# A third set of modulation rows: row slices summed by VectorE, partitions by TensorE, first expert slots in another order

## The chip, the cores and the metric

The kernel runs on one core of one Trainium2 chip. The metric is the device time of one execution in microseconds (us). Before the change it is 1288.34 us, the median of 3 runs (1288.05 to 1289.07).

## The reference, cut to what matters

```python
mod = (silu(c) @ w_ada + b_ada)                # six rows of 1024 from w_ada (1024 x 6144)
shift1, scale1, gate1, shift2, scale2, gate2 = split(mod, 6)
h = rms_norm(x, norm1_g) * (1 + scale1) + shift1
x = x + gate1 * mixer(h)       # conv branch and 8 heads of differential attention, two
                               # sigmoid gates, then w_conv_out, w_attn_out and w_o
h = rms_norm(x, norm2_g) * (1 + scale2) + shift2
x = x + gate2 * moe(h)         # top 4 of 32 experts for each of 256 tokens; each expert has
                               # w_up (1024 x 2048) and w_down (1024 x 1024), all float32
```

The six modulation rows are three sets of two: (shift1, scale1), (gate1, shift2) and (scale2, gate2). The change is about the third. scale2 is first needed when the router's weights are scaled, gate2 by the first expert.

## The kernel before, in words

Each engine has its own instruction stream, and semaphores tie the streams together; each stream is written out by hand, so an instruction that waits holds up all that stand behind it on its engine.

SBUF holds eleven slots of 2 MB (`weights`). In the first part of the program (up to about 363 us of the trace) six of them are a ring for weight blocks, in the order of the list `blocks`. SyncE issues each block's DMA once the block six places ahead of it in the list has been used (`used`, L449). The five other slots hold activations: the gates, the values, the transposed q and k (`HEAD_SLOT`, later the rows of the expert biases), the conv accumulator, and small constants.

TensorE goes through conv projections, modulation set two (`ada_rows`, L1191), eight q and k projections (`proj`, L1278), modulation set three (L1191 again), four value projections (L1278), the turning of both modulation sets (L1313) and of q and k (L1324), then eight heads. A modulation set is 32 instructions of 128x512, four at a time in four groups of 32 columns of the array. Around each head it computes scores (L1357, L1361), half of the gate projection (`channels`, L1285), the turning of the head before (`turn`, L1336), the other half, and that head's output (`attend`, L1346). Behind the heads come four `conv_out`, the turning of the head outputs (L1403), four projections by w_attn_out, and w_o (L1423). A router stage follows, and then a loop over units: each of the 32 experts has one unit per 32 of its tokens, 47 in all here, and reads its six chunks of 2 MB.

PSUM banks 0 to 3 go round in the order of the list `order`: a use waits (`fill`) until the use four places ahead of it was read and set free (`bank_free`).

VectorE does the depthwise conv (`conv`, L861, 31 taps over 8 tiles) in pieces between its other work. Before the heads: the row sums of q and k, `ada_row(1)` (L832), conv pieces, the copies of the turned modulation (L950, L952), another conv piece. In each head: maxima of the scores (L970, L972), then, when ScalarE has exponentiated them (L695), the scaled probabilities (L976 to L983), and the copy of the output of the head before (`keep_o`, L961). Behind the heads L1009 and L1010 scale the outputs, and four operations scale the router's weights (L1018 to L1021).

ScalarE does exponentials (L695), a copy of the turned probabilities (`keep_aT`, L678), the copies of the gates (L701), squares of the outputs (`attended`, L684), and in head 5 eight sigmoids over the conv branch (L716). GpSimd multiplies that branch out (L559, L562: swish), then fetches gate1 and gate2 from `modrow2` by DMA and splits the expert biases in three pieces (`parts`, L547 to L552).

The first eleven expert chunks go to the slots in the order `SLOT_ORDER`, and SyncE waits for each slot to come free (L459 to L481).

## Time and profile before

| | |
|---|---|
| median of 3 runs | 1288.34 us |
| the profiled execution | 1288.0 us |
| its span in the trace | 1286.2 us |
| TensorE busy | 1119.6 us (87%) |
| VectorE busy | 412.4 us (32%) |
| ScalarE busy | 219.0 us (17%) |
| GpSimd busy | 51.9 us (4%) |
| read from HBM | 473.03 MB, 369 GB/s over the span |

The span is the profiled execution without its start and end, 1.8 us here. Shares are averages over stages with different limits: the first part and the loop over units have to be read apart. Times within the trace count from the start of the span. In a timeline, the brackets at the end of a row say how long the engine stood idle before it and which engine's work ended that wait; "PE" is TensorE, "DVE" VectorE, "ACT" ScalarE, "POOL" GpSimd, "SPq" SyncE's queue. TensorE splits each float32 matmul, so it has two records for one instruction, and the ends of its records are modelled.

### The profile page before, as it was taken

Reading aid. Unit: us, or ns where it says so; the run is one execution under the profiler, and the core shown is the slowest. Engines: PE = TensorE matmul, PEld = TensorE weight load, DVE = VectorE, ACT = ScalarE, POOL = GpSimd, SP = SyncE. Lnnn points to the kernel's source line nnn. Section 1 sums busy time; section 2 is a strip of 40 time slices with the busy share of each in tenths; the row PEclk is TensorE's granted clock in tenths of the full one; section 3 lists DMA queues with packets and bytes.
Section 4 is the critical chain, followed back from the end, with each engine's and each line's share of the span. In section 5 each row is a group of like instructions: output and inputs, shape, how many; then the busy total and the mean of one; then the engine's idle time right before and its main releaser. Section 6 shows DMA issues by size and latency. Waiting matters only on the chain.

```text
span 1286.2 us, 19467 instructions
## 1 busy us (share of the span) xinstructions
PE 1119.6 (87%) x7976; PEld 481.5 (37%) x7976; DVE 412.4 (32%) x1129; ACT 219.0 (17%) x461; POOL 51.9 (4%) x91
## 2 busy tenths in 40 slices
PE   8999999899998665679999668979779697999995
PEld 5864458788432111123333112323123132333331
DVE  1388997631232111112223111212112131232231
ACT  1111124640121000001211001201002010112110
POOL 2000000355000000000000000000000000000000
PEclk9999999999999888789999888999889897999998
DMA  9997672266879999999999999999999999599997
GB/s 327 355 375 317 238 285 92 106 185 235 319 322 428 426 428 426 429 427 429 428 427 428 426 429 427 422 427 427 428 428 427 426 429 426 231 423 425 421 429 310
DMA packets 65562, 475.76 MB, mean 370 GB/s; under 512 B 6330, under 2 KB 18943, under 8 KB 38879
## 3 DMA queue, kind: packets, MB, share of 16 engines
q1 hardware_dynamic: 61844, 471.36, 89.1%
q0 software_dynamic: 816, 1.97, 0.6%
q10 hardware_dynamic: 2842, 1.56, 0.5%
q8 instruction: 48, 0.79, 0.2%
q14 instruction: 12, 0.09, 0.0%
HBM read 473.03 MB, written 1.05 MB: 369 GB/s over the span
## 4 chain that ended last, share of the span: by engine, by line
PE 58%; DMA 34%; ACT 3%; SPq 2%; DVE 1%; issue 1%; another core or an unknown queue 0%; ACTq 0%; DVEq 0%
DMA weights<-in_w_up 20%; PE bank L1552 17%; DMA weights<-in_w_down 13%; PE bank L1580 9%; PE bank L1285 7%; PE bank L1278 6%; PE bank L1494 5%; PE bank L1270 2%; PE bank L1423 2%; PE bank L1481 2%; PE bank L1221 2%; SPq L459 1%; PE bank L1501 1%; PE bank L1191 1%; DMA weights<-in_w_ada 1%; ACT buf_d L775 1%
## 5 line engine op out<-in xcount | busy, mean ns | idle before, releaser
L1552 PE MATMUL bank<-weights,buf_d 128*32 128x512 f32 x3008 | 391.7, 667 | 132.6 <-DMA weights<-in_w_up 132.5
L1552 PEld LDWEIGHTS bank<-weights,buf_d 128*32 128x32 f32 x3008 | 96.6, 117 | 405.6 <-DMA weights<-in_w_up 202.7
L1580 PE MATMUL bank<-weights,buf_d 128*32 128x512 f32 x1504 | 174.0, 596 | 15.3 <-DMA weights<-in_w_down 12.3
L1162 DVE TENSOR_SCALAR u_conv<-bank 128x256 f32<-128x256 f32 x47 | 19.9, 424 | 452.7 <-PE bank L1552 452.7
L771 ACT ACTIVATE u_conv<-u_conv 128x256 f32<-128x256 f32 x47 | 19.6, 416 | 665.0 <-DVE u_conv L1162 665.0
L1494 PE MATMUL bank<-buf_d 64*128 64x512 f32 x384 | 98.6, 632 | 0.9 <-DVE buf_d L1174 0.9
L861 DVE SCALAR_TENSOR_TENSOR weights<-u_conv,weights 128x256 f32<-128x256 f32 x240 | 97.7, 478 | 0.5
L1580 PEld LDWEIGHTS bank<-weights,buf_d 128*32 128x32 f32 x1504 | 42.6, 109 | 112.9 <-issue 74.5
L1278 PE MATMUL bank<-weights,buf_d 128*128 128x512 f32 x192 | 82.9, 593 | 0.0
L1174 DVE TENSOR_TENSOR buf_d<-bank,u_conv 128x512 f32<-128x512 f32 x47 | 32.5, 691 | 149.2 <-PE bank L1580 149.2
L1494 PEld LDWEIGHTS bank<-buf_d 64*128 64x128 f32 x384 | 34.7, 195 | 72.4 <-issue 72.4
L771 ACT ACT_TABLE_LOAD x47 | 60.3, 1283 | 1.4 <-issue 0.6
L1481 PE MATMUL bank<-x_tok,u_conv 128*32 128x256 f32 x768 | 59.6, 382 | 0.0
L1285 PE MATMUL bank<-buf_d,weights 128*128 128x256 f32 x256 | 58.6, 382 | 0.0
L1285 PE MATMUL bank<-weights 128*128 128x256 f32 x256 | 55.6, 379 | 0.0
L1278 PEld LDWEIGHTS bank<-weights,buf_d 128*128 128x128 f32 x192 | 36.3, 190 | 46.6 <-issue 46.6
L1285 PEld LDWEIGHTS bank<-weights 128*128 128x128 f32 x256 | 48.5, 190 | 6.5
L1285 PEld LDWEIGHTS bank<-buf_d,weights 128*128 128x128 f32 x256 | 47.4, 190 | 8.5 <-issue 2.7
L1487 PE MATMUL bank<-ident,buf_d 128*128 128x128 f32 x190 | 38.5, 308 | 0.2 <-ACT buf_d L764 0.2
L1501 PE MATMUL bank<-late,u_conv 96*32 96x512 bf16 x282 | 37.8, 391 | 0.5 <-DVE buf_d L1124 0.5
L773 ACT COPY buf_d<-bank 128x256 f32<-128x256 f32 x47 | 17.5, 372 | 108.8 <-PE bank L1481 108.8
L1142 DVE CAST u_conv<-u_conv 96x32 bf16 x47 | 8.3, 177 | 76.3 <-PE bank L1481 76.3
(274 smaller groups left out, 834.1 us busy)
## 6 DMA issues: line engine op xcount, KB each, us to landing
weights<-in_w_up SPq DMA_DIRECT2D x128, 2048.0 KB, 33.9
weights<-in_w_down SPq DMA_DIRECT2D x64, 2048.0 KB, 36.9
weights<-in_w_in SPq DMA_DIRECT2D x10, 2048.0 KB, 14.7
weights<-in_w_ada SPq DMA_DIRECT2D x8, 2048.0 KB, 17.9
weights<-in_w_ada SPq DMA_DIRECT2D x8, 1024.0 KB, 11.6
weights<-in_w_in SPq DMA_DIRECT2D x8, 512.0 KB, 10.2
weights<-in_w_in SPq DMA_DIRECT2D x4, 1024.0 KB, 12.9
weights<-in_w_conv_out SPq DMA_DIRECT2D x2, 2048.0 KB, 11.5
```

The source lines that it names most:

```text
L771: s.activation(sg, glu, ACT.Sigmoid, scale=ALPHA).then_inc(sg_ready, 1)
L861: ins = v.scalar_tensor_tensor(acc, u_conv[:, k, w:w + T], tap(k, w), acc, ALU.mult, ALU.add)
L1174: v.tensor_tensor(oe, DOWN[:, :], gate2, ALU.mult).then_inc(oe_ready, 1)
L1221: ins = t.matmul(PS[4 + k][:, T * half:T * half + T], first_conv(i)[:, kk, half, P * k:P * k + P], h1T[:, 2 * i + kk, :], start=False, sto ...
L1278: ins = t.matmul(bank(use)[:, :], lhsT[:, k, P * tt:P * tt + P], blk(n)[:, k, :], start=(k == 0), stop=(k == KD - 1))
L1285: ins = t.matmul(bank(use)[:, T * j:T * j + T], blk(n)[:, k, at:at + P], rhs[:, k, :], start=(k == 0), stop=(k == KD - 1))
L1481: ins = t.matmul(GX[SLOTS * g:SLOTS * g + SLOTS, 0:T], pick[:, tt, :], x_tok[:, tt, T * g:T * g + T], start=(tt == 0), stop=(tt == TT - 1))
L1487: ins = t.transpose(bank_[:, at + P * r:at + P * r + P], src.rearrange("p (c r) -> p r c", r=2)[:, r, :], ident[:])
L1494: ins = t.matmul(Y[tt][i][:, :], Cmb[rows, P * tt:P * tt + P], oe[rows, :], start=False, stop=True, skip_group_check=True)
L1501: t.matmul(bank_[SLOTS * g:SLOTS * g + SLOTS, :], sel, rows(g), start=True, stop=False)
L1552: ins = t.matmul(UP[SLOTS * g:SLOTS * g + SLOTS, :], xgT[:, r, SLOTS * j:SLOTS * j + SLOTS], up_group(w[:, r, :], g), start=False, stop=(j ...
L1580: ins = t.matmul(DOWN[rows, :], actT[:, r, at:at + SLOTS], w[:, g, r, NB * i:NB * i + NB], start=(r == 1 and h == 0 and g == 0), stop=(h = ...
```

## The change: what it does

The third modulation set is no longer summed over k by TensorE. Its weights come as four blocks of two row slices, 128x2048 each. VectorE now multiplies slice 0 by silu(c), a value per partition, and adds each further slice times silu(c) to the sum before it (`mod_product`, eight operations, in place in the blocks). What is left, the sum over 128 partitions, TensorE does with a matrix of ones (`sum_rows`, four instructions in place of 32). Two products stand at the end of each of heads 5, 6 and 7 (`MOD_AT`), and two behind the scaling of the head outputs. `sum_rows` stands behind the first `conv_out`, the turning of this set behind the second. `ada_row(1)` and the copy of the turned set go along; so do the operations on the router's weights, now behind the fourth `conv_out`.

The four blocks stand behind the gate blocks in `blocks`, and the ring's semaphores follow: the blocks of w_attn_out and the first of w_o now wait for products. The bias row of the third set is loaded straight into `modrow2`. GpSimd waits for the two sets before its DMAs of gate1 and gate2, no longer ahead of the swish. In `SLOT_ORDER` the slot of q and k moves from the fourth chunk to the eighth.

```diff
-SLOT_ORDER = (0, VALUE_SLOT, 1, HEAD_SLOT, 2, 3, CONV_SLOT, GATE_SLOT, 4, 5, SMALL_SLOT)
+SLOT_ORDER = (0, VALUE_SLOT, 1, 2, 3, CONV_SLOT, GATE_SLOT, HEAD_SLOT, 4, 5, SMALL_SLOT)
+MOD_AT = 5
...
-        ADA0[1] = len(blocks)
-        blocks += [ada_block(8 * NB, i) for i in range(4)]
         V0 = len(blocks)
         blocks += [block_of(w_in, NB * i) for i in range(8, 10)]
         GATE0 = len(blocks)
         blocks += [block_of(w_in, NB * i) for i in range(10, 14)]
+        ADA0[1] = len(blocks)
+        blocks += [ada_block(8 * NB, i) for i in range(4)]
...
-        order += [("ada", 1)] + [("v", i) for i in range(4)] + [("mod2T", 0), ("mod2T", 1)] + [("qkT", i) for i in range(8)]
+        order += [("v", i) for i in range(4)] + [("mod2T", 0)] + [("qkT", i) for i in range(8)]
...
-        order += [("y_conv", i) for i in range(3)] + [("oT", i) for i in range(4)] + [("y_conv", 3)]
+        order += [("y_conv", 0), ("ada", 1), ("y_conv", 1), ("mod2T", 1), ("y_conv", 2)]
+        order += [("oT", i) for i in range(4)] + [("y_conv", 3)]
...
+            used[ADA0[1] + i] = (mod_summed, 2 * i + 3)
...
-            sp.wait_ge(ebias_ready, 3 * PARTS)
-            load_chunk(0, 3)
             for i in range(2):
                 sp.wait_ge(*used[AOUT0 + i])
-                load_chunk(0, 4 + i)
+                load_chunk(0, 3 + i)
             full(sp, YA_USE + 3)
+            load_chunk(0, 5)
+            sp.wait_ge(mixed, 4)
             load_chunk(1, 0)
-            sp.wait_ge(mixed, 4)
+            sp.wait_ge(ebias_ready, 3 * PARTS)
             load_chunk(1, 1)
...
+            def mod_product(k):
+                w, seen = (blk(ADA0[1] + j // 2, 2)[:, j % 2, :] for j in (k, max(k - 1, 0)))
+                if k % 2 == 0:
+                    dve.wait_ge(blk_full[place(ADA0[1] + k // 2)], 16 * loads_before[ADA0[1] + k // 2])
+                if k:
+                    dve.wait_ge(mod_summed, k)
+                    ins = v.scalar_tensor_tensor(w, w, c_act[:, k, 0:1], seen, ALU.mult, ALU.add)
+                else:
+                    ins = v.tensor_scalar(w, w, c_act[:, 0, 0:1], None, ALU.mult)
+                ins.then_inc(mod_summed, 1)
...
+                if h >= MOD_AT:
+                    for k in (0, 1):
+                        mod_product(2 * (h - MOD_AT) + k)
             keep_o(HEADS - 1)
...
+            for k in (6, 7):
+                mod_product(k)
...
-            fill(pe, ADA_USE[1])
-            for i in range(4):
-                ada_rows(ADA_USE[1], ADA0[1], i)
...
+            def sum_rows():
+                use = ADA_USE[1]
+                fill(pe, use)
+                pe.wait_ge(mod_summed, KD)
+                total = blk(ADA0[1] + 3, 2)[:, 1, :]
+                for gi in range(4):
+                    ins = t.matmul(bank(use)[32 * gi:32 * gi + 32, :], ones[:, 0:32], total[:, NB * gi:NB * gi + NB],
+                                   start=True, stop=True)
+                ins.then_inc(bank_full[use % 4], 1)
...
-            for i in range(3):
-                conv_out(i)
+            conv_out(0)
+            sum_rows()
+            conv_out(1)
+            turn_rows(1)
+            conv_out(2)
```

**Place 1: TensorE between the value projections and the heads.** Before: the last value projection (L1278), both modulation sets turned (L1313), q and k turned (L1324).

```order
L1278 MATMUL bank1<-weights,buf_d 128x512 [waits bank_free1]
L1278 MATMUL bank1<-weights,buf_d 128x512 x7
L1313 MATMUL bank2<-ident,late 128x128 [waits bank_free0,bank_free2]
L1313 MATMUL bank2<-ident,late 128x128 x3
L1313 MATMUL bank3<-ident,late 128x128 [waits bank_free1,bank_free3]
L1313 MATMUL bank3<-ident,late 128x128 x3
L1324 MATMUL bank0<-ident,weights 128x128 [waits qk_ready,bank_free0]
L1324 MATMUL bank0<-ident,weights 128x128 x3
L1324 MATMUL bank1<-ident,weights 128x128 [waits qk_ready,bank_free1]
L1324 MATMUL bank1<-ident,weights 128x128 x3
L1324 MATMUL bank2<-ident,weights 128x128 [waits qk_ready,bank_free2]
```

Now (L1309, L1341 and L1364 are the same three):

```order
L1309 MATMUL bank0<-weights,buf_d 128x512 [waits bank_free0]
L1309 MATMUL bank0<-weights,buf_d 128x512 x7
L1341 MATMUL bank1<-ident,late 128x128 [waits bank_free0,bank_free1]
L1341 MATMUL bank1<-ident,late 128x128 x3
L1364 MATMUL bank2<-ident,weights 128x128 [waits qk_ready,bank_free2]
L1364 MATMUL bank2<-ident,weights 128x128 x3
L1364 MATMUL bank3<-ident,weights 128x128 [waits qk_ready,bank_free3]
L1364 MATMUL bank3<-ident,weights 128x128 x3
L1364 MATMUL bank0<-ident,weights 128x128 [waits qk_ready,bank_free0]
L1364 MATMUL bank0<-ident,weights 128x128 x3
L1364 MATMUL bank1<-ident,weights 128x128 [waits qk_ready,bank_free1]
```

One turned set is gone from here, and the wait for the bank that the other one fills stands at the fourth turning of q and k (bank1) where it stood at the third (bank2).

**Place 2: VectorE at the end of head 6 and the start of head 7.** Before: the probabilities of head 6 (L976 to L983), the output of head 5 (L961), the maxima of head 7 (L970).

```order
L976 RECIPROCAL weights<-weights 128x4 [waits exp_done]
L977 TENSOR_SCALAR weights<-weights 128x2 [waits dve_step]
L982 TENSOR_SCALAR weights<-weights 128x128 [waits bank_full3,dve_step]
L983 SCALAR_TENSOR_TENSOR weights<-weights 128x128 [waits dve_step]
L982 TENSOR_SCALAR weights<-weights 128x256
L983 SCALAR_TENSOR_TENSOR weights<-weights 128x256 [waits dve_step]
L961 COPY weights<-bank0 128x2x128 [waits o_ready]
L970 TENSOR_REDUCE weights<-bank6 128x1 [waits sc_full]
```

Now (L991 to L998, L976 and L985 are the same operations):

```order
L991 RECIPROCAL weights<-weights 128x4 [waits exp_done]
L992 TENSOR_SCALAR weights<-weights 128x2 [waits dve_step]
L997 TENSOR_SCALAR weights<-weights 128x128 [waits bank_full1,dve_step]
L998 SCALAR_TENSOR_TENSOR weights<-weights 128x128 [waits dve_step]
L997 TENSOR_SCALAR weights<-weights 128x256
L998 SCALAR_TENSOR_TENSOR weights<-weights 128x256 [waits dve_step]
L976 COPY weights<-bank2 128x2x128 [waits o_ready]
L848 SCALAR_TENSOR_TENSOR weights<-weights 128x2048 [waits mod_summed,blk_full3]
L848 SCALAR_TENSOR_TENSOR weights<-weights 128x2048 [waits mod_summed]
L985 TENSOR_REDUCE weights<-bank6 128x1 [waits sc_full]
```

Two products over rows of 2048 stand between head 6 and the maxima of head 7.

**Place 3: behind the heads.** TensorE before: three `conv_out` (L1285), then the outputs are turned (L1403).

```order
L1285 MATMUL bank2<-weights 128x256 [waits bank_free2,blk_full0,swish_ready]
L1285 MATMUL bank2<-weights 128x256 x15
L1285 MATMUL bank3<-weights 128x256 [waits bank_free3]
L1285 MATMUL bank3<-weights 128x256 x15
L1285 MATMUL bank0<-weights 128x256 [waits bank_free0,blk_full1]
L1285 MATMUL bank0<-weights 128x256 x15
L1403 MATMUL bank1<-ident,weights 128x128 [waits bank_free1,on_ready]
L1403 MATMUL bank1<-ident,weights 128x128 x3
```

TensorE now (L1316 is `conv_out`, L1351 `sum_rows`, L1341 the turning of the third set):

```order
L1316 MATMUL bank0<-weights 128x256 [waits bank_free0,blk_full0,swish_ready]
L1316 MATMUL bank0<-weights 128x256 x15
L1351 MATMUL bank1<-weights 32x512 [waits mod_summed,bank_free1]
L1351 MATMUL bank1<-weights 32x512 x3
L1316 MATMUL bank2<-weights 128x256 [waits bank_free2]
L1316 MATMUL bank2<-weights 128x256 x15
L1341 MATMUL bank3<-ident,late 128x128 [waits bank_free1,bank_free3]
L1341 MATMUL bank3<-ident,late 128x128 x3
L1316 MATMUL bank0<-weights 128x256 [waits bank_free0,blk_full1]
L1316 MATMUL bank0<-weights 128x256 x15
```

VectorE now, from the last two products in the heads: products L848, `keep_o` L976, scaling L1027 and L1028, products, the conv output L1039, `ada_row` L840.

```order
L848 SCALAR_TENSOR_TENSOR weights<-weights 128x2048 [waits mod_summed,blk_full4]
L848 SCALAR_TENSOR_TENSOR weights<-weights 128x2048 [waits mod_summed]
L976 COPY weights<-bank3 128x2x128 [waits o_ready]
L1027 RECIPROCAL weights<-weights 128x16 [waits bank_free3,o_ready]
L1028 TENSOR_TENSOR weights<-weights 128x2048 [waits dve_step]
L848 SCALAR_TENSOR_TENSOR weights<-weights 128x2048 [waits mod_summed,blk_full5]
L848 SCALAR_TENSOR_TENSOR weights<-weights 128x2048 [waits mod_summed]
L1039 SCALAR_TENSOR_TENSOR weights<-bank0,weights 128x256 [waits bank_full0,gate_ready]
L1039 SCALAR_TENSOR_TENSOR weights<-bank0,weights 128x256
L840 TENSOR_TENSOR late<-bank1,late 128x512 [waits bank_full1,in_rows2]
L1039 SCALAR_TENSOR_TENSOR weights<-bank2,weights 128x256 [waits bank_full2]
```

`sum_rows` waits for all eight products, and the second and third `conv_out` stand behind it on TensorE.

## Rows read from the trace of the kernel before

**Rows 1.** The page's 40 slices of 32.2 us: the rate of the DMA engines

```profile
GB/s 327 355 375 317 238 285 92 106 185 235 319 322 428 426 428 426 429 427 429 428 427 428 426 429 427 422 427 427 428 428 427 426 429 426 231 423 425 421 429 310
```

**Rows 2.** Windows: engines' busy time, TensorE clock, DMA share, GB/s

```profile
340.00:345.00 5.00, 5.00 (x13) 2.28 (x12) 1.39 (x2) 0.29 (x1) 0.00 (x0) 1.00 0.25 56
355.00:360.00 5.00, 4.72 (x33) 2.17 (x33) 3.78 (x22) 2.29 (x7) 0.32 (x1) 1.00 0.36 152
360.00:365.00 5.00, 3.55 (x30) 1.83 (x30) 3.52 (x18) 2.02 (x3) 0.00 (x0) 0.89 0.32 59
365.00:370.00 5.00, 5.00 (x40) 1.47 (x36) 0.72 (x4) 0.00 (x0) 0.00 (x0) 0.77 0.94 397
```

**Rows 3.** Timeline of SyncE's DMA issues, 340 to 370: start, length, what

```profile
362.98 4.42 SPq L459 DMA_DIRECT2D weights<-in_w_down  x2
```

**Rows 4.** Timeline of TensorE, 130 to 285: start us, length us, what

```profile
144.65 7.07 PE L1191 MATMUL bank<-weights 128*32 128x512 f32 x64
151.66 27.73 PE L1278 MATMUL bank<-weights,buf_d 128*128 128x512 f32 x64
179.23 1.11 PE L1313 MATMUL bank<-ident,late 128*128 128x128 f32 x8
180.17 3.66 PE L1324 MATMUL bank<-ident,weights 128*128 128x128 f32 x32
185.08 0.48 PE L1357 MATMUL bank<-weights 128*128 128x384 bf16 x2 [1.25 <-ACT weights L672]
```

**Rows 5.** Timeline of VectorE, 140 to 300, the same stretch

```profile
159.82 0.68 DVE L832 TENSOR_TENSOR late<-bank,weights 128x512 f32<-128x512 f32 x1
160.42 11.28 DVE L861 SCALAR_TENSOR_TENSOR weights<-u_conv,weights 128x256 f32<-128x256 f32 x28
...
180.18 0.16 DVE L950 COPY weights<-bank 128x8 f32<-128x8 f32 x1
...
186.92 1.14 DVE L970 TENSOR_REDUCE weights<-bank 128x1 f32<-128x128 f32 x4
```

**Rows 6.** The same timeline, a wait in head 3

```profile
222.56 0.42 DVE L961 COPY weights<-bank 128x256 f32<-128x256 f32 x1 [2.12 <-ACT weights L684]
```

**Rows 7.** The same timeline, heads 6 and 7

```profile
252.80 0.18 DVE L976 RECIPROCAL weights<-weights 128x4 f32<-128x4 f32 x1 [6.50 <-ACT weights L695]
...
255.22 0.41 DVE L961 COPY weights<-bank 128x256 f32<-128x256 f32 x1
255.56 1.13 DVE L970 TENSOR_REDUCE weights<-bank 128x1 f32<-128x128 f32 x4
...
259.83 0.35 DVE L983 SCALAR_TENSOR_TENSOR weights<-weights 128x128 f32<-128x128 f32 x1
...
260.49 0.48 DVE L983 SCALAR_TENSOR_TENSOR weights<-weights 128x256 f32<-128x256 f32 x1
```

**Rows 8.** VectorE's timeline, operations over wide rows

```profile
11.12 1.42 DVE L805 TENSOR_SCALAR weights<-x_tok,weights 128x1024 f32<-128x1024 f32 x2
...
268.22 2.29 DVE L1010 TENSOR_TENSOR weights<-weights 128x2048 f32<-128x2048 f32 x1
```

**Rows 9.** Timelines of GpSimd and VectorE, in heads 5 and 6

```profile
246.52 0.55 POOL L559 TENSOR_SCALAR weights<-weights 128x256 f32<-128x256 f32 x1 [235.67 <-ACT u_conv L716]
...
253.71 0.64 POOL L562 TENSOR_TENSOR weights<-weights,u_conv 128x256 f32<-128x256 f32 x1
253.74 0.75 DVE L983 SCALAR_TENSOR_TENSOR weights<-weights 128x128 f32<-128x128 f32 x1
```

**Rows 10.** Timeline of TensorE, 262 to 350

```profile
265.45 20.89 PE L1285 MATMUL bank<-weights 128*128 128x256 f32 x96
286.18 1.91 PE L1403 MATMUL bank<-ident,weights 128*128 128x128 f32 x16
```

**Rows 11.** Timeline of TensorE, 408 to 535: one chunk's 16 matmuls each

```profile
420.81 1.92 PE L1552 MATMUL bank<-weights,buf_d 128*32 128x512 f32 x16 [1.69 <-DMA weights<-in_w_up]
425.69 3.43 PE L1552 MATMUL bank<-weights,buf_d 128*32 128x512 f32 x16 [2.96 <-DMA weights<-in_w_up]
```

More of the change, by code:

```diff
@@ L570, in _ @@
                     pool.wait_ge(swish_ready, KD)
+                    for gi in range(2):
+                        pool.wait_ge(bank_free[ADA_USE[gi] % 4], ADA_USE[gi] // 4 + 1)
                     for i in range(2):
@@ L1306, in _, with turn_rows @@
                 value(i)
-            for gi in range(2):
+            def turn_rows(gi):
                 use = M2T_USE[gi]
```

62 lines of the change are left out of this document (36 added, 26 removed).

## The prediction

> **What bounds the kernel now.** I read the page's slices first, since they part the program in two. From slice 13 on (386 us) the DMA engines move 421 to 429 GB/s, but for slice 35 at 231 and the last [rows 1]: the loop over units is bound by the expert weights, and nothing of the change is in it. Next I asked what hands over between the two parts. In the windows ahead of unit 0 the DMA share is 0.25, 0.36 and 0.32, and 0.94 from 365 us on [rows 2]. The queue is not short of bandwidth there: the slots are full, and the eleventh chunk is issued only at 362.98, when the router stage is over [rows 3]. So the stream of weights starts from full slots at the moment in which TensorE starts unit 0. If TensorE gets there later by d, the first freed slot, the stream and the end are later by d; that holds as long as ten chunks still land before. The question is thus only how unit 0's start moves. Third, the timelines of the first part, engine by engine, for who waits for whom.
>
> **The change, part by part.** I take the shift against the profiled execution (1288.0 us, which is the span of 1286.2 and 1.8 around it; the median of the runs is 0.3 above it). Positive is later.
>
> *1. Ahead of the heads.* TensorE loses 32 instructions, 7.0 us (144.65 to 151.66 [rows 4]), and one turned set, 0.5 us (half of 179.23 to 180.17 [rows 4]). It would reach the heads 7.5 us earlier, if no one else counted. But the third turning of q and k before, the fourth now, needs the bank that VectorE's copy L950 frees, and L950 stands behind conv pieces. VectorE has no idle time in that stretch; L832 is followed by L861 and so on until 180.18 [rows 5]. Only L832 leaves, 0.60 us (159.82 to 160.42 [rows 5]). L950 comes at 179.58 and ends at 179.74. TensorE by then: values done at 179.23 - 7.01 = 172.2, one set 0.5, three turnings of 3.66 / 8 = 0.46 each [rows 4]: 174.1. It waits 5.6 us, does five turnings (2.3 us), then waits as before 1.25 us for ScalarE's copies [rows 4]: the heads start at 183.3 in place of 185.08. Gain: 1.8 us of 7.5. VectorE's own first maxima come from 186.92 to about 186.1 (0.60 and the 0.2 of L952), early enough for that pace. Later, in head 3, VectorE waits 2.12 us for squares that follow TensorE's `attend` [rows 6], so there the chain goes by TensorE, and what it has won at the heads' start arrives in head 5.
>
> That wait has a price of its own: the clock. In the unit loop 16 matmuls after a gap of 1.69 us take 1.92 us, and after one of 2.96 us 3.43 us [rows 11]: about 1.5 us is lost to the lower level. Ahead of unit 0 the granted clock falls to 0.89 and 0.77 in two windows of 5 us [rows 2], which is 0.22 and 0.46 of 5 us at half speed and thus 0.55 + 1.15 = 1.7 us of work. After 5.6 us of gap I expect such a loss, in turnings and the first gate projection: anything from nothing to twice that, 3.4 us. This term lies between -1.8 and +1.6; I take 0, the gain eaten by the clock.
>
> *2. In heads 6 and 7.* A product reads and writes 2048 elements per partition. L1010, the same width from two SBUF inputs, takes 2.29 us [rows 8]; the first product has one input, and L805 takes 1.42 / 2 = 0.71 for 1024 [rows 8], so 1.4. The pair at the end of head 5 (3.7 us) lies in VectorE's gap of 6.50 us before L976 [rows 7], where it waits for ScalarE's sigmoids and exponentials; I cost it at nothing. If that cover were short by x, head 6 would be late by x. The next pair has no cover. In the unshifted times: L961 at 255.22, the pair 2 x 2.34 (0.05 for the link), so the maxima of head 7 start at 260.3 instead of 255.56, 4.7 us late. Queued behind them are ScalarE's exponentials of head 7, and behind those, in ScalarE's order, the copy that `attend(6)` needs; TensorE stands there. VectorE's last probability operation was at 260.49 + 0.48 [rows 7], and is now at 265.7.
>
> GpSimd is still in its swish there. L983 of 128x128 took 0.75 us when it began 0.03 us after GpSimd's L562 [rows 9], and 0.35 in the next head [rows 7]: it ended 0.14 us after L562 did. So a product that meets a GpSimd operation may wait 0.6 us for it. Two products: up to 1.2 us.
>
> The Trainium skill ("SBUF — State Buffer", on the engine side of the ports) has the rule that VectorE's operations with two SBUF inputs and GpSimd's lock a shared port pair for a whole instruction, so that "the other fully blocks". By that rule the swish, too, stands still during each product. Rows 9 agree as to VectorE's side. This is the page's rule against the change; it would make nothing else late by my times, as the next rival works out from the swish's own length.
>
> *3. Behind the heads.* VectorE is a chain without gaps now: `keep_o` 0.41, products 4 and 5 4.7, `keep_o` 0.42, reciprocal and L1010 2.6 [rows 8], products 6 and 7 4.7. From 265.7: 278.6, and 279.8 with the 1.2 us from GpSimd. `sum_rows` waits for it. `conv_out(0)` started at 265.45 before and takes 20.89 / 3 = 6.96 us [rows 10], so it would end at 272.4; late probabilities of head 7 push it on by up to 3 or 4 us, for its turning can't start before 265.7. So TensorE waits 3 to 7 us there; how long doesn't enter the sum, as the eighth product's end does. Behind the wait: `sum_rows` 7.0 / 8 = 0.9 us (one round of four instructions of eight [rows 4]), `conv_out(1)` 6.96, the turned set 0.5, `conv_out(2)` 6.96: 15.3 us. The turning of the head outputs starts at 293.9 to 295.1, where it stood at 286.18 [rows 10]: +7.7 to +8.9. I take 8.3. Everything after it on TensorE runs without a gap up to the router, so nothing gives it back.
>
> That gap costs clock again, between nothing and the 1.7 us of above; I take 1.3.
>
> *4. At nothing.* The router's weights (2.4 us of VectorE) now lie between the last conv output and the first w_attn_out result, under 7 us of `conv_out`-like matmuls [rows 10]. The blocks of w_attn_out and w_o now wait for products and for `sum_rows`, so they are issued between 258 and 281, and are needed at about 304 and 332 (295 + 1.9 + 7, and four times 7 more [rows 10]); a block takes 5 us at the 428 GB/s of rows 1. GpSimd's biases follow `ada_row(1)`, about 281, and come some twenty us later than before; they hold back only the eighth chunk, with three queued ahead of it, and the first unit. Were they later than unit 0, it would wait for them. If ten chunks were not landed at unit 0, the missing part would come on top; I see none.
>
> Sum: 0 + 8.3 + 1.3 = 9.6, and the bounds are -1.8 + 7.7 + 0 = 5.9 and 1.6 + 8.9 + 1.7 = 12.2. 1288.0 + 9.6 = 1297.6, with the 0.3 of the median 1297.9; the clock's two terms are my softest and both can come out at nothing, so I say 1297.3. The likeliest case's own range is 1294.2 to 1300.5.
>
> **Rivals.**
> - *The products hide.* If a product cost half of L1010, 1.15 us, the chain of part 3 would run from 263.3 and end at 271.3 (0.41 + 2.3 + 0.42 + 2.6 + 2.3), before `conv_out(0)` does at 272.4. Left are 1.4 us of `sum_rows` and turning against up to 1.8 us gained ahead of the heads: 1287.9 to 1289.7. For it: in heads 6 and 7 VectorE does idle [rows 7]. Against: L1010, and the wait in its own chain. 9 in 100.
> - *Faster.* The mechanism is that TensorE's 7 us count in full at the start of the heads, because the fourth turning doesn't in truth wait for L950, and the heads follow. It decides from where VectorE's first maxima come, 186.1; they bind at most until head 2. Then -7.5 + 1.4, and the products' wait takes its share, up to 8 us: from 1282.5 if they hide, 1290 if not. For it: only that TensorE is the busiest engine. Against: rows 5 show no idle time on VectorE. 4 in 100 for the part under 1285.8.
> - *The swish is late.* GpSimd's 16 operations, eight of 0.55 and eight of 0.64 us, start at 246.52 [rows 9] and make 10 us with the gaps between them. By the lock they stand still in product 1 and in the pair of head 6, 7 us together: they end at about 264, ahead of even the old start of `conv_out(0)`, 265.45 [rows 10]. Should each operation also lose a start to VectorE's other two-input ones and so run into products 4 and 5 (4.7 us), they end at 270 to 276. `conv_out(0)` then ends at 277 to 283, and what passes 279.8 comes on top, up to 3.2 us: 1297.5 to 1301. 12 in 100.
> - *The start of unit 0 moves, the end doesn't,* because the loop has slack for it (slice 35 shows the stream idle once [rows 1]). Then 1288.3. Against: the stream starts from full slots, so it can't have run ahead. 3 in 100.
>
> **How the numbers follow.** The forecast as worked out has 72 in 100. My range is 1290.5 to 1301.5: it takes in that case with the bounds of the clock and the lock and most of the third rival, and leaves out most of the first, the second and the fourth. This kernel's runs can tell about 0.2% (2.6 us) from no change. Faster by more: 0.04. Within: 0.11 (the first and fourth rival and a little of the forecast's lower tail). Slower by more: 0.85.
>
> **What would show it.** Right: a wait of 5 to 6 us on TensorE among the turnings of q and k, ended by VectorE's copy; heads that start at 183 to 185; eight rows of 2048 on VectorE at 2.3 us (the first 1.4), with the head-7 maxima 5 us later; a wait of 4 to 5 us before L1351, ended by L848; the turning of the outputs near 295; unit 0 at 370 to 375 instead of just behind 362.98 [rows 3]; the loop's length unchanged. Wrong: products near 1 us, no wait before L1351, DMA still short of chunks at unit 0, or a loop that is shorter or longer by more than 1 us.

## The result, and the profile after

The changed kernel takes 1298.11 us, the median of 6 runs (1297.6 to 1299.55), against 1288.24 us of 6 runs of the kernel before on the same chip (1287.83 to 1289.07). The ratio is 1.0075 with a 95% interval of 1.0064 to 1.0086: slower by 9.9 us. The forecast was 1297.3, with a range of 1290.5 to 1301.5. The profiled execution of the changed kernel took 1297.6 us, its span 1295.9; before they were 1288.0 and 1286.2.

| place | before | after | shift |
|---|---|---|---|
| TensorE starts the heads' scores | 185.08 [rows 4] | 185.39 | +0.3 |
| VectorE's maxima of head 7 | 255.56 [rows 7] | 261.25 | +5.7 |
| TensorE starts the conv outputs | 265.45 [rows 10] | 269.04 | +3.6 |
| TensorE turns the head outputs | 286.18 [rows 10] | 294.72 | +8.5 |
| SyncE issues the eleventh chunk | 362.98 [rows 3] | 371.76 | +8.8 |
| end of the span | 1286.2 | 1295.9 | +9.7 |

The first view is the timeline of TensorE in the changed kernel (start us, length us, engine, line, what, count, and in brackets the idle time before it and who ended it). It answers to rows 4 and 10.

```profile
172.50 1.47 PE L1364 MATMUL bank<-ident,weights 128*128 128x128 f32 x12
179.98 4.53 PE L1364 MATMUL bank<-ident,weights 128*128 128x128 f32 x20 [6.01 <-DVE weights L968]
185.39 0.48 PE L1397 MATMUL bank<-weights 128*128 128x384 bf16 x2 [0.88 <-ACT weights L679]
...
264.85 0.46 PE L1386 MATMUL bank<-weights 128*128 128x128 f32 x2 [1.72 <-ACT weights L685]
...
266.45 0.52 PE L1376 MATMUL bank<-ident,weights 128*128 128x128 f32 x3 [0.69 <-DVE weights L998]
267.63 0.77 PE L1386 MATMUL bank<-weights 128*128 128x128 f32 x2 [0.66 <-ACT weights L685]
...
269.04 9.41 PE L1316 MATMUL bank<-weights 128*128 128x256 f32 x32
279.33 1.07 PE L1351 MATMUL bank<-weights 128*32 128x512 f32 x8 [0.88 <-DVE weights L848]
280.33 7.17 PE L1316 MATMUL bank<-weights 128*128 128x256 f32 x32
...
287.81 7.07 PE L1316 MATMUL bank<-weights 128*128 128x256 f32 x32
294.72 1.91 PE L1446 MATMUL bank<-ident,weights 128*128 128x128 f32 x16
```

TensorE comes to the turnings 7.7 us earlier than in rows 4 (172.50 against 180.17), stands still for 6.01 us until VectorE's copy L968, and then takes 4.53 us for five turnings where eight took 3.66 before. The heads start later than before. In heads 6 and 7 there are three short waits. The first conv output takes 9.41 us where the third takes 7.07, and in front of `sum_rows` (L1351) TensorE waits only 0.88 us.

The windows of the changed kernel name the reason for the two slow pieces (us from the span's start; then busy time and instructions of TensorE's matmuls, its weight loads, VectorE, ScalarE and GpSimd; the granted clock of TensorE; the DMA share; GB/s).

```profile
176.00:179.00 3.00, 0.00 (x0) 0.00 (x0) 3.00 (x9) 0.00 (x0) 0.00 (x0) 0.87 0.91 382
179.00:184.00 5.00, 4.02 (x19) 4.02 (x20) 4.96 (x15) 2.06 (x4) 0.00 (x0) 0.50 0.00 0
...
265.00:270.00 5.00, 3.65 (x18) 3.10 (x19) 4.75 (x7) 2.24 (x12) 0.00 (x0) 0.69 1.05 329
270.00:275.00 5.00, 5.00 (x16) 4.07 (x15) 4.86 (x5) 4.96 (x5) 0.00 (x0) 0.62 1.04 342
275.00:280.00 5.00, 4.12 (x25) 2.88 (x23) 4.94 (x4) 1.56 (x1) 0.00 (x0) 1.00 1.05 387
```

A clock of 0.50 is the lower of the two levels, 1.2 GHz. It falls while TensorE stands still before L968's copy, and again behind the waits of heads 6 and 7.

The third view is VectorE's timeline in the changed kernel, heads 5 to 7 and what follows. It answers to rows 7 and 8.

```profile
245.08 1.28 DVE L850 TENSOR_SCALAR weights<-weights 128x2048 f32<-128x2048 f32 x1
246.40 2.35 DVE L848 SCALAR_TENSOR_TENSOR weights<-weights 128x2048 f32<-128x2048 f32 x1
...
253.13 0.18 DVE L991 RECIPROCAL weights<-weights 128x4 f32<-128x4 f32 x1 [3.12 <-ACT weights L702]
...
256.37 4.95 DVE L848 SCALAR_TENSOR_TENSOR weights<-weights 128x2048 f32<-128x2048 f32 x2
261.25 1.14 DVE L985 TENSOR_REDUCE weights<-bank 128x1 f32<-128x128 f32 x4
...
265.82 0.48 DVE L998 SCALAR_TENSOR_TENSOR weights<-weights 128x256 f32<-128x256 f32 x1
...
266.79 4.73 DVE L848 SCALAR_TENSOR_TENSOR weights<-weights 128x2048 f32<-128x2048 f32 x2
...
272.25 2.29 DVE L1028 TENSOR_TENSOR weights<-weights 128x2048 f32<-128x2048 f32 x1
274.45 4.73 DVE L848 SCALAR_TENSOR_TENSOR weights<-weights 128x2048 f32<-128x2048 f32 x2
```

The pair of head 5 fits into VectorE's gap, of which 3.12 us are left out of 6.50 [rows 7]. The pair of head 6 has no cover and puts the maxima of head 7 at 261.25. From 265.82 on VectorE has no gap that matters, and the last pair ends at 279.1. `sum_rows` starts 0.2 us later.

### The profile page after: what moved, and what is told of

Its sections match the earlier page's. It is cut to its first block, busy times and chain, and to the rows that moved or that the text cites. A ratio compares the mean times of both kernels' runs of the same rounds, so it can differ in the third digit from the quotient of the medians.

```text
span 1295.9 us, 19372 instructions
## 1 busy us (share of the span) xinstructions
PE 1119.5 (86%) x7920; PEld 484.5 (37%) x7920; DVE 430.6 (33%) x1137; ACT 219.4 (17%) x461; POOL 57.8 (4%) x91
## 4 chain that ended last, share of the span: by engine, by line
PE 52%; DMA 31%; DVE 9%; ACT 3%; SPq 3%; another core or an unknown queue 1%; issue 1%; ACTq 0%; DVEq 0%
PE bank L1595 18%; DMA weights<-in_w_up 18%; DMA weights<-in_w_down 12%; PE bank L1623 9%; PE bank L1316 6%; PE bank L1537 5%; DVE weights L880 4%; SPq L462 2%; PE bank L1301 2%; PE bank L1466 2%; PE bank L1524 2%; PE bank L1252 2%; PE bank L1544 1%; DVE weights L848 1%; DMA weights<-in_w_ada 1%
## 5 line engine op out<-in xcount | busy, mean ns | idle before, releaser
L1309 PE MATMUL bank<-weights,buf_d 128*128 128x512 f32 x192 | 82.7, 593 | 0.0
L1316 PE MATMUL bank<-buf_d,weights 128*128 128x256 f32 x256 | 58.6, 383 | 0.0
L1316 PE MATMUL bank<-weights 128*128 128x256 f32 x256 | 58.4, 391 | 0.0
L1309 PEld LDWEIGHTS bank<-weights,buf_d 128*128 128x128 f32 x192 | 36.5, 190 | 46.2 <-issue 46.2
L1316 PEld LDWEIGHTS bank<-weights 128*128 128x128 f32 x256 | 50.2, 197 | 7.8 <-issue 0.8
L1316 PEld LDWEIGHTS bank<-buf_d,weights 128*128 128x128 f32 x256 | 47.5, 190 | 8.4 <-issue 2.6
```

The lines of the kernel that those rows point to most:

```text
L1309: ins = t.matmul(bank(use)[:, :], lhsT[:, k, P * tt:P * tt + P], blk(n)[:, k, :], start=(k == 0), stop=(k == KD - 1))
L1316: ins = t.matmul(bank(use)[:, T * j:T * j + T], blk(n)[:, k, at:at + P], rhs[:, k, :], start=(k == 0), stop=(k == KD - 1))
```

## The experiments

Each ran against the kernel before on the same chip, but not all ten on one chip, so a difference of two experiments is taken with the kernel before beside each. "Loop" is the span less the start of the eleventh chunk's DMA, in the profiled execution; before it is 923.2 us, after 924.1.

**1. The order of the slots alone.** The kernel before, with the new `SLOT_ORDER` and SyncE's waits of the changed kernel.

```diff
-SLOT_ORDER = (0, VALUE_SLOT, 1, HEAD_SLOT, 2, 3, CONV_SLOT, GATE_SLOT, 4, 5, SMALL_SLOT)
+SLOT_ORDER = (0, VALUE_SLOT, 1, 2, 3, CONV_SLOT, GATE_SLOT, HEAD_SLOT, 4, 5, SMALL_SLOT)
```

> The kernel before with the new order of the first expert slots and SyncE's waits for it, nothing else. Theory (the order costs nothing, since all slots are full when TensorE reaches unit 0): SyncE issues the eleventh chunk at 362.98 +/- 0.3 as before, and the time is 1288.2 +/- 0.6. Rival (the new placement of the chunks is what makes the loop over units 0.9 us longer after the change): eleventh chunk at 362.98, but a time of 1289.1.

Measured: 1288.39 us (11 runs) against 1288.8 (17 runs), ratio 1.0 [0.9991, 1.0008]; eleventh chunk at 362.71, loop 923.2. In the kernel before, the order of the slots is worth nothing, so the loss comes with the modulation set.

**2. Half of each product.** The products go over the first 1024 columns of 2048: this kernel leaves gate2 out.

```diff
-w, seen = (blk(ADA0[1] + j // 2, 2)[:, j % 2, :] for j in (k, max(k - 1, 0)))
+w, seen = (blk(ADA0[1] + j // 2, 2)[:, j % 2, 0:D] for j in (k, max(k - 1, 0)))
```

> The changed kernel with products over the first 1024 of 2048 columns: scale2 is summed as before and so is the routing, gate2 is left out. Theory (the time is lost because eight products lie on VectorE's path from head 6 to sum_rows): a product takes 1.2 us, the waits of 1.72, 0.69 and 0.66 us in heads 6 and 7 go but for about 0.3, and so does the fall of the clock at 266 us; the outputs are turned at 286.2 + 0.3 + 1.4 = 287.9 instead of 294.7, and the time is 1290.1 (1289.4 to 1291.0). Rival (the ring's new order, GpSimd's later waits or the bank at the fourth turning set it): 1295 or more.

Measured: 1292.32 us (6 runs), ratio 1.0032 [1.0019, 1.0044]; eleventh chunk at 366.08, loop 923.2. TensorE's timeline of this kernel:

```profile
179.94 4.53 PE L1364 MATMUL bank<-ident,weights 128*128 128x128 f32 x20 [5.95 <-DVE weights L968]
...
265.94 7.07 PE L1316 MATMUL bank<-weights 128*128 128x256 f32 x32
273.65 1.07 PE L1351 MATMUL bank<-weights 128*32 128x512 f32 x8 [0.65 <-DVE weights L848]
...
289.04 1.91 PE L1446 MATMUL bank<-ident,weights 128*128 128x128 f32 x16
```

The wait ahead of the heads is the same (5.95 us, and 4.53 for five turnings); the turning of the head outputs is 2.86 us late instead of 8.54. The length of the products sets 5.7 of the 8.5 us. The other 2.9 are not lost ahead of the heads, which start only 0.3 us late: the conv outputs start 0.5 us late, TensorE waits 0.65 us for L848, and `sum_rows` and the turned set, about 1.5 us, now stand in this stretch; these are 2.6 of them. The expectation (287.9 for the turning, 1289.4 to 1291.0 for the time) had no wait in front of `sum_rows`, and both came out above it.

**3. The copy ahead of the conv pieces.** L968, which frees the bank of the fourth turning, eight taps earlier.

```diff
-            conv(3, 0, 11)
+            conv(3, 0, 3)
             ...
-            conv(3, 11, 19)
+            conv(3, 3, 19)
```

> The changed kernel with VectorE's copy of the turned second set moved ahead of eight conv taps, so that it comes at about 174 instead of 179.8. Theory (only that copy holds TensorE's 6.0 us, and VectorE holds what comes next): no wait among the turnings, heads start at 177.4 instead of 185.4, and TensorE then waits about 5 us ahead of the turning of head 0, whose probabilities VectorE still ends at 195.3; turning at 195.4 instead of 198.5. Gain 3.1 us less what the clock loses in that gap (0 to 1.7): 1295.0 to 1296.7. Rival A (VectorE's path alone sets the heads, the wait was free): 1298.1. Rival B (all 7.5 us come through): 1290.6.

Measured: 1297.26 us (5 runs), ratio 1.0067 [1.0054, 1.008]; eleventh chunk at 372.21, loop 923.3. TensorE's timeline:

```profile
172.98 3.66 PE L1364 MATMUL bank<-ident,weights 128*128 128x128 f32 x32
177.89 0.48 PE L1397 MATMUL bank<-weights 128*128 128x384 bf16 x2 [1.25 <-ACT weights L679]
...
195.78 0.58 PE L1376 MATMUL bank<-ident,weights 128*128 128x128 f32 x3 [4.62 <-DVE weights L998]
196.16 5.28 PE L1316 MATMUL bank<-buf_d,weights 128*128 128x256 f32 x16
...
267.35 7.07 PE L1316 MATMUL bank<-weights 128*128 128x256 f32 x32
278.31 1.94 PE L1351 MATMUL bank<-weights 128*32 128x512 f32 x8 [3.89 <-DVE weights L848]
280.18 7.78 PE L1316 MATMUL bank<-weights 128*128 128x256 f32 x32
...
295.16 1.91 PE L1446 MATMUL bank<-ident,weights 128*128 128x128 f32 x16
```

This is the best of the runs to learn from. The heads start at 177.89, the whole 7.2 us earlier; the wait of 6.0 us is gone, and is back as 4.62 us one head later, since VectorE still owes the same conv pieces. Behind that wait a gate projection half takes 5.28 us where its like takes 3.62 at the full clock. Then the first conv output runs at the full clock (7.07) and is done early, and TensorE waits 3.89 us in front of `sum_rows`, which then takes 1.94 instead of 1.07 and the next conv output 7.78 instead of the changed kernel's 7.17. The outputs are turned at 295.16, within 0.5 us of the changed kernel. So the place where TensorE waits and where its clock falls moves about, and the end hardly does: it hangs on VectorE's eighth product, which comes 1.0 us earlier (`sum_rows` at 278.31 instead of 279.33), and on the lower clock behind it, which costs 1.5. The time was expected at 1295.0 to 1296.7, with a gain of 3.1 us less the clock; it lies above that.

**4. `sum_rows` later.** Behind the third conv output, and the turning of its rows behind the fourth. The cut shows TensorE's side; the order of the PSUM banks and VectorE's copies follow it.

```diff
-            conv_out(0)
+            for i in range(3):
+                conv_out(i)
             sum_rows()
-            conv_out(1)
-            turn_rows(1)
-            conv_out(2)
             ...
             conv_out(3)
+            turn_rows(1)
```

> The changed kernel with sum_rows behind the third conv_out and the turning of the third set behind the fourth; products where they were. Theory from the trace after (the wait ahead of sum_rows is only 0.88 us, because the heads end 3.5 us later and the first conv_out runs at the lower clock): time 0.9 us less, 1297.2 (1296.7 to 1297.8). Rival (my prediction's account, a wait of 3 to 7 us at sum_rows that a later place would save): 1295 or less.

Measured: 1298.8 us (6 runs, 1295.63 to 1301.44), ratio 1.0076 [1.0062, 1.009]; eleventh chunk at 372.18, loop 925.5. TensorE's timeline:

```profile
187.70 7.88 PE L1316 MATMUL bank<-buf_d,weights 128*128 128x256 f32 x32
...
271.12 22.55 PE L1316 MATMUL bank<-weights 128*128 128x256 f32 x96
293.61 1.06 PE L1351 MATMUL bank<-weights 128*32 128x512 f32 x8
294.61 1.97 PE L1444 MATMUL bank<-ident,weights 128*128 128x128 f32 x16
```

No wait is left in front of `sum_rows`, and the time is no better. That does not say that the later place is worth nothing, since two other things differ. In this execution the clock stayed low longer after the wait ahead of the heads (the first gate projection 7.88 us instead of 7.17), and the second head's scores start at 195.41 instead of 193.67, 1.7 us later. From there to the turning of the outputs it is 99.2 us instead of 101.05. Of these 1.85 us, 0.5 is the turned set, which now comes later: about 1.4 us are won. The loop then is 1.4 us longer than after. This edit also makes the biases late: `ada_row(1)` comes at 294.81 instead of 280.53, GpSimd's last bias part ends at 359.8 instead of 335.8, and the eighth, ninth and tenth chunk leave only at 359.86. Windows of this kernel:

```profile
350.00:355.00 5.00, 5.00 (x13) 2.15 (x12) 1.96 (x3) 0.72 (x2) 2.71 (x2) 1.00 0.16 59
355.00:360.00 5.00, 5.00 (x20) 2.83 (x19) 2.35 (x5) 0.45 (x1) 4.63 (x4) 1.00 0.00 0
```

The DMA engines stand still there; experiments 9 and 10 show what that costs. The profiled execution is 1.8 us longer than the changed kernel's, and 1.7 - 1.4 + 1.4 is about that. The expected time was 1296.7 to 1297.8; the account of the prediction (a wait of 3 to 7 us that a later place would save, 1295 or less) is ruled out for this arrangement, since the wait was 0.88 us.

**5. The products spread.** One pair stays in head 5; the other three go ahead of VectorE's first three conv results; on TensorE (not in the cut) `sum_rows` stands ahead of the fourth conv output, the turning of its rows behind it.

```diff
-                if h >= MOD_AT:
+                if h == MOD_AT:
...
-            for k in (6, 7):
-                mod_product(k)
...
-            mix_conv(0)
+            for i in range(3):
+                mod_product(2 * i + 2)
+                mod_product(2 * i + 3)
+                mix_conv(i)
```

> The changed kernel with only products 0 and 1 in the heads (head 5); the other six behind the scaling of the outputs, a pair ahead of each use of a conv_out result, sum_rows ahead of the fourth conv_out, the turning of the set behind it. The same eight products, but where VectorE waits for TensorE anyway. Theory (the change costs its time because the pairs of heads 6 and 7 and the last pair lie on VectorE's path): none of the waits of 1.72, 0.69 and 0.66 us in heads 6 and 7, no fall of the clock at 266 us, outputs turned at 286.2 + 0.3 = 286.5, unit 0 later than before by 0.3 + 0.9 + 0.5 = 1.7 us: 1290.5 (1289.6 to 1291.6), 7.5 us less than the change. Rival (the products cost because VectorE does them at all): within 2 us of the change, 1296 to 1298.5.

Measured: 1292.84 us (6 runs), ratio 1.0038 [1.0026, 1.005]; eleventh chunk at 366.75, loop 926.4. TensorE's timeline:

```profile
179.70 4.53 PE L1362 MATMUL bank<-ident,weights 128*128 128x128 f32 x20 [6.01 <-DVE weights L968]
...
187.42 8.02 PE L1314 MATMUL bank<-buf_d,weights 128*128 128x256 f32 x32
...
267.39 20.89 PE L1314 MATMUL bank<-weights 128*128 128x256 f32 x96
288.11 2.09 PE L1441 MATMUL bank<-ident,weights 128*128 128x128 f32 x16
```

With no pair in heads 6 and 7 the waits of 1.72 and 0.69 us there are gone, and the conv outputs run at the full clock. A good half of the loss goes with them: the outputs are turned 1.9 us late instead of 8.5, and all of that was lost in the first head, behind the wait of 6.01 us, where the clock makes the first gate projection 8.02 us. Behind the outputs come `sum_rows` and the turned set, which the kernel before has behind it by then; from the turning to w_o it is 38.1 us instead of 36.3. These 1.8 us make up the 3.8 us of the eleventh chunk. The loop, however, was 3 us longer; experiments 9 and 10 take that up. The time lies above the expected 1289.6 to 1291.6, which had neither the clock nor the loop in it, and the profiled execution (1294.87) is 2.0 us above the median.

**6. Experiments 3 and 5 together.**

```diff
-            conv(3, 0, 11)
+            conv(3, 0, 3)
             ...
-            conv(3, 11, 19)
+            conv(3, 3, 19)
```

> The kernel e5_spread with the copy of the second set ahead of eight conv taps as in e3_early_copy. In that run the heads started 7.5 us earlier, TensorE waited 4.62 us for VectorE's probabilities of head 0, and the clock fell behind that wait; 1.0 us was left in head 6. Theory (TensorE's seven us ahead of the heads are VectorE's to give): 1.0 to 2.7 us less than e5_spread, 1287.8 to 1289.5. Rival (the gap's clock eats it all): 1290.5.

Measured: 1292.97 us (5 runs), ratio 1.0036 [1.0022, 1.005]; eleventh chunk at 364.70, loop 926.2. The heads start at 177.41. Again VectorE's debt comes back in head 0, as 4.66 us of wait, and the clock falls behind it; the outputs are turned at 286.06, just when the kernel before does it. The profiled execution's first part is 2 us better than in experiment 5, and the median is not: neither the expected 1287.8 to 1289.5 nor its rival's 1290.5 was met.

**7. The debt paid later.** Experiment 6, with VectorE's conv pieces spread over three heads instead of two, and the steps of the conv branch's layer norm and the products' first pair one head later.

```diff
-MEAN_AT, VAR_AT = 2, 4
+MEAN_AT, VAR_AT = 3, 5
-MOD_AT = 5
+MOD_AT = 6
-            conv(3, 3, 19)
+            conv(3, 3, 11)
-                if h < 2:
-                    conv(3, (19, 26)[h], (26, TAPS)[h])
+                if h < 3:
+                    conv(3, (11, 19, 26)[h], (19, 26, TAPS)[h])
```

> The kernel e6_spread_early with VectorE's conv pieces moved one head back (the last three in heads 0, 1 and 2), the layer norm's steps one head later (MEAN_AT, VAR_AT 3 and 5) and the first pair of products in head 6, so that VectorE has the probabilities of head 0 some 5 us sooner. Theory (with VectorE's order changed, what TensorE saves ahead of the heads comes through): no wait over 3 us at the turning of head 0, no fall of the clock there, first conv_out 5 to 8 us earlier than before (265.45) unless the swish holds it, and a time of 1281 to 1285. Rival (the layer norm's chain bounds the heads wherever it stands): 1287 to 1290.

Measured: 1291.36 us (10 runs), ratio 1.0026 [1.0017, 1.0036]; eleventh chunk at 361.76, loop 926.0. TensorE's timeline:

```profile
260.85 22.61 PE L1314 MATMUL bank<-weights 128*128 128x256 f32 x96
283.30 1.91 PE L1441 MATMUL bank<-ident,weights 128*128 128x128 f32 x16
```

There is no gap in head 0. Of the 8.0 us by which the heads start earlier (177.09), 4.6 are left at the conv outputs and 2.9 at the turning of the head outputs, since the conv outputs, behind waits of 0.95, 1.75 and 0.66 us, take 22.61 us instead of 20.89. Unit 0 starts 1.2 us earlier than before the change, and the kernel is still slower. Both expected times were missed (1281 to 1285, and 1287 to 1290 for the rival). The profiled execution (1289.49) is the fastest of the ten, 1.9 us below the median.

**8. The later layer norm alone,** in the kernel before.

```diff
-MEAN_AT, VAR_AT = 2, 4
+MEAN_AT, VAR_AT = 3, 5
```

> The kernel before with the layer norm's steps one head later (MEAN_AT, VAR_AT 3 and 5) and nothing else: what that move alone gives, for comparison with e7_norm_later. Theory (in the kernel before TensorE is busy up to head 3 and the norm's chain costs it 3.4 us of waits in heads 4 to 6, which may go, while the swish ends one head later and may hold the first conv_out): between 3.4 us less and 1 us more, 1285 to 1290, likeliest 1287. Rival (all of e7's gain comes from this move): as fast as e7_norm_later.

Measured: 1290.76 us (10 runs), ratio 1.0016 [1.0007, 1.0026]; eleventh chunk at 365.88, loop 925.3. Moving the norm costs something where nothing was won for it: TensorE waits 1.30 us for L983 in head 7, and the three conv outputs take 22.57 us instead of 20.89. The expectation was 1285 to 1290, likeliest 1287; it was missed. The profiled execution (1292.95) lies 2.2 us above the median, so its loop is not to be read as this kernel's own. Its biases are early, and from the eleventh to the thirty-fifth chunk it takes the 76.3 us of the kernel before: a loop can be 2 us longer for another reason than late chunks, which no run names.

**9. The late biases.** GpSimd splits the unit biases into parts in `HEAD_SLOT`, and the eighth chunk waits for that slot. SyncE's issues are in order, so the ninth and tenth chunk wait too. Experiment 7 with that slot filled by the tenth chunk:

```diff
-SLOT_ORDER = (0, VALUE_SLOT, 1, 2, 3, CONV_SLOT, GATE_SLOT, HEAD_SLOT, 4, 5, SMALL_SLOT)
+SLOT_ORDER = (0, VALUE_SLOT, 1, 2, 3, CONV_SLOT, GATE_SLOT, 4, 5, HEAD_SLOT, SMALL_SLOT)
...
-            sp.wait_ge(ebias_ready, 3 * PARTS)
-            load_chunk(1, 1)
             for i in range(2):
                 sp.wait_ge(*used[WO0 + i])
-                load_chunk(1, 2 + i)
+                load_chunk(1, 1 + i)
+            sp.wait_ge(ebias_ready, 3 * PARTS)
+            load_chunk(1, 3)
```

> e7_norm_later with one thing more: the slot in which GpSimd stages the unit biases is filled by the tenth chunk instead of the eighth, so that the two slots of w_o are filled as soon as w_o is used up. In e7 the eighth chunk waits 26.9 us, until GpSimd's last bias part at 350.1, and the ninth and tenth, whose slots are free at about 335 and 349, queue behind it on SyncE; the DMA engines stand still from 342 to 351 and unit 0 begins with three chunks still to land, and from the first refill to the end it is 926.0 us instead of 923.2. Theory L (late bias parts make the loop longer): the ninth and tenth chunk (now eighth and ninth) leave at about 335 and 349, the first refill stays at 361.8, the span behind it is 923.2 to 924, the time 1287.2 to 1288.6, the ratio 0.999 to 1.0002. Rival K (the longer loop comes from TensorE's clock in the loop, or from the routing, not from the chunks): span behind the first refill 926 as in e7, time 1291.4.

Measured: 1287.62 us (11 runs, 1286.88 to 1289.21) against 1288.63 (21 runs), ratio 0.9992 [0.9983, 1.0001]; eleventh chunk at 361.85, loop 923.6. First SyncE's wait and two windows of experiment 7:

```profile
SPq L462 <- POOL late L555: 26.9, 1, 26.9
...
340.00:345.00 5.00, 5.00 (x13) 2.24 (x12) 2.14 (x3) 0.72 (x2) 2.42 (x2) 1.00 0.09 26
345.00:350.00 5.00, 5.00 (x21) 2.85 (x20) 2.81 (x5) 0.63 (x2) 4.79 (x4) 1.00 0.00 0
```

and the same of this kernel (waits: engine and line, waited for, us in total, times, longest):

```profile
SPq L462 <- POOL late L555: 1.1, 1, 1.1
...
340.00:345.00 5.00, 5.00 (x13) 2.16 (x12) 2.05 (x3) 0.72 (x2) 2.10 (x2) 1.00 0.53 134
345.00:350.00 5.00, 5.00 (x21) 2.85 (x20) 3.04 (x5) 0.54 (x2) 4.79 (x4) 1.00 0.83 341
```

GpSimd is as late as before (its last bias part ends at 350.5, in experiment 7 at 350.1), but the DMA engines no longer stand still from 342 to 351. The chunks that are waited for have landed when the refills begin: from the issue of the eleventh chunk to that of the thirty-fifth it is 79.5 us in experiment 7 and 76.3 here, which is the 76.3 of the kernel before. The loop is 2.4 us shorter in the profile. The one edit mends the stretch that was too long, and experiment 10 repeats it: the longer loop of experiment 7's trace came from the late chunks. The medians differ by 3.7 us, 1.3 more than the loop; the two kernels ran on different chips, though the kernel before took 1288.49 and 1288.63 there, and experiment 7's trace is its fastest execution. Where the 1.3 us lie is not shown.

**10. The same exchange in experiment 5.**

> e5_spread with the same exchange of slots. In e5 the eighth chunk left at 354.9, behind a wait of 26.3 us for GpSimd's last bias part, the first refill at 366.75, and 926.4 us followed. Theory L: 923.2 to 924 us follow, so 1289.4 to 1290.8 us in all, ratio 1.001 to 1.002; rival K: 1292.8 as in e5.

Measured: 1292.16 us (11 runs, 1289.07 to 1293.69), ratio 1.0023 [1.0014, 1.0032]; eleventh chunk at 366.88, loop 924.3. The first stretch of the loop is mended here too (76.5 us instead of 78.7), and the loop is 2.1 us shorter in the profile. The medians, though, are only 0.7 us apart, and 1292.16 is above what was expected. The runs lie 4.6 us apart. The first part of the two traces is the same: a wait of 6.0 us ahead of the heads, a first gate projection of 8.02 and 8.04 us, the eleventh chunk at 366.75 and 366.88. How much of the missing 1.4 us is the first part of the executions without a trace, and how much the loop's own variation, was not told apart.

Experiment 9 is the only version with the new modulation set that is not slower than the kernel before. Its median is 1.0 us lower, and the interval still holds 1.

## Why the prediction was right, and where its steps missed

The forecast was 1297.3 and the time 1298.1. The way there was right in its main steps: TensorE's 7 us don't arrive, and VectorE's chain of products sets when the head outputs are turned. Two of its terms stood in the wrong place or size, and that they nearly cancel is luck.

- *Nothing of the 7.5 us on TensorE arrives at the heads.* Right. The forecast had a wait of 5.6 us for VectorE's copy and a term of 0 between -1.8 and +1.6; it was 6.01 us, and the heads started 0.3 us late (185.39, just outside the 183 to 185 named as a sign), since the lower clock made five turnings take 4.53 us. Experiment 3 takes away the reason it named (the copy behind the conv pieces), and the wait goes. It shows besides that freeing the bank earlier helps little (a loss of 8.5 us in place of 9.9): most of the wait stands one head later.
- *Heads 6 and 7.* The pair of head 5 cost nothing, and the first product took 1.28 us (forecast 1.4). The pair of head 6 took 4.95 us and the maxima of head 7 came at 261.25, against 260.3: 0.8 us were there before the pair began, 0.3 of them from the heads' start. The last probability operation ended at 266.3, forecast 265.7.
- *The chain of VectorE.* Forecast to end at 278.6 to 279.8, it ended at 279.1. GpSimd's share in it, put at up to 1.2 us, was 0.2. Experiment 2 halves the products and gets 5.7 of the 8.5 us back, experiment 5 moves them and gets 6.6 back. The outputs were turned 8.54 us late; the sum had 0 + 8.3.
- *The wait in front of `sum_rows`.* Missed: 3 to 7 us were forecast (4 to 5 among the signs), 0.88 us was measured. The prediction said that its length does not enter the sum, which held. But it had the conv output in front of it end at 272.4 plus up to 4 us, at the full clock; it started at 269.04, behind three waits, and ran 9.41 us, much of it at the lower clock. At the 7.07 us that it takes in experiment 3, the wait would have been 3.2 us (an estimate: 0.88 + 9.41 - 7.07).
- *The clock behind that wait.* Missed: 1.3 us were put after `sum_rows`; there the conv outputs take 7.17 and 7.07, so the term was 0 in the changed kernel's trace. The clock had fallen earlier, over the first conv output, where it lay inside a time that TensorE would have waited anyway. Experiment 3 shows the arrangement that was forecast: 3.89 us of wait, then 0.87 + 0.61 us lost, about 1.5. There the size of the term is right, and the outputs come only 0.4 us later than after because the eighth product ended 1.0 us sooner.
- *The loop unchanged.* Within the 1 us that was given, but it was 0.9 us longer in the profiled execution (924.1 against 923.2), and this made up for the clock term that wasn't there: 8.5 us at the turning, 0.2 from there to the eleventh chunk, and 0.9 make the 9.7 of the span (8.54 + 0.24 + 0.9). With the loop that the prediction took as unchanged it would have been 8.8, against a worked sum of 9.6. Experiment 3, with the same products and as late biases, has a loop of 923.3, so it is no cost of the change that could be named; experiment 8 shows that the loop of one execution can be 2 us longer without late chunks. It stays open.
- *Biases that come some twenty microseconds later cost nothing.* Right here: GpSimd's last part ended at 335.8, and the eighth chunk waited 2.7 us for it. It was closer than it looked. Experiments 4 to 7 push it to 350 to 360, and their loops are 2 to 3 us longer. The sentence on the eleventh chunk ("as long as ten chunks still land before") was the right condition to name.
- *The rivals.* A product took 2.35 to 2.48 us, not 1.15, so the products did not hide. The swish ended at 263.2 (about 264 was worked out), before the conv outputs, so it was not late. Two small sums of the rivals don't come out: 1288.3 - 7.5 + 1.4 is 1282.2 and not 1282.5, and the first and fourth rival are 0.12 together, more than the 0.11 given to "within". Neither bears on the forecast.

The lock between the engines was weighed as a rule that changes no number, and the trace bears it out on GpSimd's side. GpSimd's timeline in the changed kernel:

```profile
246.82 2.35 POOL L560 TENSOR_SCALAR weights<-weights 128x256 f32<-128x256 f32 x1 [235.98 <-ACT u_conv L723]
...
249.97 0.56 POOL L560 TENSOR_SCALAR weights<-weights 128x256 f32<-128x256 f32 x1
250.61 0.64 POOL L563 TENSOR_TENSOR weights<-weights,u_conv 128x256 f32<-128x256 f32 x1
...
256.60 2.58 POOL L560 TENSOR_SCALAR weights<-weights 128x256 f32<-128x256 f32 x1
259.27 2.64 POOL L563 TENSOR_TENSOR weights<-weights,u_conv 128x256 f32<-128x256 f32 x1
```

Three operations lie under the three products that met the swish (L848 at 246.40, and two from 256.37), and each takes about as long as a product instead of 0.56 or 0.64 us: 5.8 us more in all. That agrees with the rule of the Trainium skill ("SBUF — State Buffer", section "SBUF: two separate sides") that the other engine is shut out for a whole instruction. VectorE paid less: 4.95 us for a pair that takes 4.73 without GpSimd.

## What to carry to other kernels

Work taken from one engine is worth only what the engine that it waits for lets through: before moving it, find the first wait behind it, and the engine whose chain has no gap there; here TensorE gave up 7 us of work and VectorE got 18 us, 14.4 of them in the one stretch where the end hung on it. Moved work is cheap only in a gap of the receiver that is longer than it, piece by piece (the pair in head 5 cost nothing, the same pair one head later 5 us). Where loads are issued in order, put the slot that is freed by the slowest side chain last: that was worth 2.4 and 2.1 us of the loop in the traces of experiments 9 and 10 (3.7 and 0.7 in the medians), and in the kernel before, whose side chain ended in time, a later place of that slot was worth nothing (experiment 1). Read a variant's whole timeline: experiment 4 won 1.4 us where its edit stood and lost them in the loop, by biases that the same edit made late.

## What the runs showed of the hardware

Two things were not expected. In all seven traces with a wait of 4.6 to 6.0 us on TensorE, work at the lower clock followed it, and the cost was not the same each time: after the same wait of 6.0 us the first gate projection took 7.17 us in two traces and 7.88, 8.02 and 8.04 in three others. The runs of the kernels with that wait of 6.0 us spread by 2.0 us (the changed kernel) to 5.8 us (experiment 4: 1295.63 to 1301.44), those of the kernel before by 2.3 to 3.3 us in 17 to 21 runs a chip. What makes this spread is not shown, as only one execution of each kernel has a trace, and experiments 7 and 8, without such a wait, spread by 3.6 and 4.1 us too. And three waits of 1.72, 0.69 and 0.66 us, close together, were also followed by the lower clock in the changed kernel (9.41 us for the first conv output) but not in experiment 3, where the same three waits came before one of 7.07 us.
